# A deeper second attention pipeline, a last weight slab split in quarters, and query matmuls inside the norm's transposes

**Profiler page.** One profiled execution on the slowest core, in us unless ns is written; L12 is line 12 of the kernel. 1 busy time (PEld: TensorE's weight loads), 2 busy tenths in 40 slices (PEclk: granted clock), 3 DMA queues, 4 the chain that ended last, 5 costly groups with the idle time before them and its releaser, 6 DMA issues.

```text
span 1508.5 us, 23679 instructions
## 1 busy us (share of the span) xinstructions
PE 1486.8 (99%) x9345; PEld 1307.4 (87%) x9345; DVE 1059.3 (70%) x1375; ACT 810.5 (54%) x1072; POOL 33.2 (2%) x58
## 2 busy tenths in 40 slices
PE   8999999999999999999999999999999999999998
PEld 8988988888888889998988888888889988888886
DVE  7999766667656576976766567666576966856566
ACT  7887553434444455766544445544456675554443
POOL 2011000000000001000000000000001000000000
PEclk9999999999999999999999999999999999999999
DMA  9423555557455676534645666365775525546652
GB/s 258 140 84 113 173 177 195 195 181 245 160 198 191 195 231 172 154 113 119 217 139 195 194 221 222 114 221 175 240 223 144 168 80 161 180 151 199 205 172 108
DMA packets 207020, 264.92 MB, mean 176 GB/s; under 512 B 14186, under 2 KB 176356, under 8 KB 206948
## 3 DMA queue, kind: packets, MB, share of 16 engines
q1 hardware_dynamic: 206884, 263.91, 54.8%
q10 hardware_dynamic: 64, 0.02, 0.0%
HBM read 262.86 MB, written 1.05 MB: 175 GB/s over the span
## 4 chain that ended last, share of the span: by engine, by line
PE 87%; DVE 3%; ACT 1%; issue 0%; DVEq 0%; ACTq 0%
PE bank L467 46%; PE bank L521 23%; PE bank L525 12%; PE bank L2124 2%; PE bank L2138 1%; PE bank L2153 1%; DVE wl L434 1%; PE bank L882 1%; PE bank L2128 0%; ACT wh L427 0%; PE bank L2155 0%; PE bank L2161 0%; DVE u_parts L956 0%; PE bank L2229 0%; PE bank L2275 0%
## 5 line engine op out<-in xcount | busy, mean ns | idle before, releaser
L434 DVE TENSOR_TENSOR wl<-raw,wh 128x2048 fp32r<-128x2048 f32 (+4 forms) x238 | 516.7, 2186 | 173.1 <-ACT wh L427 171.7
L427 ACT CAST wh<-raw 128x2048 fp32r<-128x2048 f32 (+4 forms) x238 | 428.5, 1814 | 108.0 <-PE bank L467 105.5
L521 PE MATMUL bank<-u_parts,wh 128*128 128x512 f32 x1520 | 380.0, 392 | 0.1
L521 PEld LDWEIGHTS bank<-u_parts,wh 128*128 128x128 f32 x1520 | 276.4, 189 | 52.4 <-issue 0.8
L467 PE MATMUL bank<-u_parts,wh 128*128 128x256 f32 (+1 forms) x1280 | 238.5, 287 | 0.5 <-DVE wl L434 0.4
L525 PEld LDWEIGHTS bank<-u_parts,wl 128*128 128x128 f32 x1520 | 207.4, 190 | 14.8
L525 PE MATMUL bank<-u_parts,wl 128*128 128x256 f32 x1520 | 211.9, 282 | 0.0
L467 PEld LDWEIGHTS bank<-u_parts,wh 128*128 128x128 f32 (+1 forms) x1280 | 197.8, 190 | 2.9 <-issue 1.6
L467 PE MATMUL bank<-u_parts,wl 128*128 128x256 f32 (+1 forms) x640 | 180.6, 282 | 0.0
L467 PE MATMUL bank<-wh,hh 128*128 128x512 f32 x440 | 172.2, 391 | 0.5
L467 PE MATMUL bank<-wl,hh 128*128 128x512 f32 x440 | 171.8, 390 | 0.0
(11 more groups left out here) (385 smaller groups left out, 1784.3 us busy)
## 6 DMA issues: line engine op xcount, KB each, us to landing
raw<-ffn_wg SPq DMA_DIRECT2D x44, 1024.0 KB, 5.3
raw<-ffn_wu SPq DMA_DIRECT2D x44, 1024.0 KB, 5.3
raw<-ffn_wd SPq DMA_DIRECT2D x44, 1024.0 KB, 5.0
raw<-w_ff SPq DMA_DIRECT2D x32, 1024.0 KB, 5.2
raw<-w_in SPq DMA_DIRECT2D x28, 1024.0 KB, 5.5
raw<-w_out SPq DMA_DIRECT2D x12, 1024.0 KB, 5.0
raw<-w_gate SPq DMA_DIRECT2D x8, 1024.0 KB, 5.6
raw<-w_in SPq DMA_DIRECT2D x16, 512.0 KB, 7.3
```

What stands on the lines that cost most here:

```text
L427: ins = act.copy(dst, src)
L434: ins = dve.tensor_tensor(dst, src, upper.bitcast(F32), ALU.subtract)
L521: return pe.matmul(two(bank[b + f]), slab_view(wh, slot, KD, WCOLS)[:, k, f * P:(f + 1) * P], u_parts[:, k, :, :], start=k == 0, stop=Fals ...
```

**Starting point.**

- time, median of 3 runs: 1510.05 us (1510.04 to 1510.14)
- profiled execution: time, span: 1510.26 us, 1508.5 us
- TensorE matmuls busy (PE): 1486.8 us, 99%
- TensorE weight loads (PEld, overlap PE): 1307.4 us, 87%
- VectorE (DVE): 1059.3 us, 70%
- ScalarE (ACT): 810.5 us, 54%
- granted TensorE clock: 0.999 of full speed
- weights and other reads from HBM: 262.86 MB, 175 GB/s over the span

**Task.**

```python
hid = jax.nn.relu(rmsnorm(h, norm_mlp[l]) @ w_ff1[l])     # first block, 4096 wide
h = h + (hid * hid) @ w_ff2[l]
...
# second block, one layer
x = layer_norm(ALPHA * x + 0.5 * swiglu(x, ffn1_wg[l], ffn1_wu[l], ffn1_wd[l]), ln_f1_g[l], ln_f1_b[l])
c_q, c_kv, k_pe, q_n, kv_n, g_n, gate_m, gate_n = jnp.split(x @ w_in, offsets, axis=-1)
...
# 8 heads of latent attention, then for 8 more heads a selected and a window attention each
s = (jnp.einsum('bqhd,bkhd->bhqk', qn, k_nope) + jnp.einsum('bqhd,bkd->bhqk', qp, k_pe)) * scale
s = jnp.where(kpos[None, :] <= qpos[:, None], s, NEG)
p = jax.nn.softmax(s, axis=-1).astype(v.dtype)
o = jnp.einsum('bhqk,bkhd->bqhd', p, v)
...
y = jax.nn.sigmoid(gate_m) * (o_m @ w_proj_mla) + jax.nn.sigmoid(gate_n) * (o_n @ w_proj_nsa)
x = layer_norm(ALPHA * x + y @ w_out, ln_mix_g[l], ln_mix_b[l])
```

**Change tried.** Three places are touched.

- The first feed-forward's last down slab is split in quarters, two before and two behind the second hidden tile; TensorE takes the slab's first use by hidden tile, waiting for single quarters.
- In both layers the two first slabs of the input projection are taken together (`opening_tokens`): matmuls of the second one stand between the two halves of the norm's transposes for the second 128 tokens.
- The second attention's step on TensorE becomes: values of pair s-3, scores of pair s, transposes of pair s-2, both gate quarters. Probabilities get a third pair of buffers; ScalarE and VectorE take the output evictions at the head of a step, and the last steps are woven with the first projection slab, whose second half comes in two tiles.

The diff, without the new semaphore's line and a change of an index in `dve_weigh` that is the same as that in `act_exp`:

```diff
@@ -444,14 +445,16 @@
             if j == 1:
                 ins.then_inc(rounded[slot], 1)
 
-        def dve_split_quarter(dve, n, j):
+        def dve_split_quarter(dve, n, j, part=None):
             _w, _p, slot, u = slabs[n]
             if j == 0:
                 dve.wait_ge(rounded[slot], u + 1)
             words = slab_words(_w, _p)
             c = slice(j * words // 4, (j + 1) * words // 4)
             ins = dve.tensor_tensor(wl[:, slot, c], raw[:, slot, c], wh[:, slot, c].bitcast(F32), ALU.subtract)
-            if j == 3:
+            if part is not None:
+                ins.then_inc(part, 1)
+            elif j == 3:
                 ins.then_inc(split[slot], 1)
 
         def pe_slab(pe, n, more=0):
@@ -485,6 +488,12 @@
                          feats(slab_view(wh, slot, 2, D)[:, k, :], half), feats(slab_view(wl, slot, 2, D)[:, k, :], half), False, False)
             return mm
 
+        def rows_tile(pe, slot, b0, xh, xl, k, tt, half):
+
+            t = slice(tt * P, (tt + 1) * P)
+            return mm3(pe, two(bank[b0 + 2 * tt + half]), xh[:, k, t], xl[:, k, t],
+                       feats(slab_view(wh, slot, 2, D)[:, k, :], half), feats(slab_view(wl, slot, 2, D)[:, k, :], half), False, False)
+
         def rows_pe(pe, slot, b0, xh, xl, k0, j):
 
             for tt in range(NTT):
@@ -498,9 +507,23 @@
             slot_a, *a = wait_a()
             for half in range(2):
                 rows_part(pe, slot_a, b0, *a, 0, half)
-            slot_b, *b = wait_b()
-            for half in range(2):
-                rows_part(pe, slot_b, b0, *b, 0, half).then_inc(tok_half, 1)
+            if j == 2:
+                slot_b, b = slabs[LAST_SLAB[j]][2], (lasth, lastl, 0)
+                for k in range(2):
+                    if k == 1:
+                        wait_b()
+                    for half in range(2):
+                        if k + half < 2:
+                            pe.wait_ge(down_part, 2 * k + half + 1)
+                        else:
+                            pe_slab(pe, LAST_SLAB[j])
+                        mm = rows_tile(pe, slot_b, b0, lasth, lastl, k, 0, half)
+                        if k == 1:
+                            mm.then_inc(tok_half, 1)
+            else:
+                slot_b, *b = wait_b()
+                for half in range(2):
+                    rows_part(pe, slot_b, b0, *b, 0, half).then_inc(tok_half, 1)
             for half in range(2):
                 mm = rows_part(pe, slot_a, b0, *a, 1, half)
             mm.then_inc(used[slot_a], 1)
@@ -735,7 +758,8 @@
                         if f == 0:
                             dve.wait_ge(tile_half, net + 1)
                         else:
-                            between()
+                            for q in range(2):
+                                dve_split_quarter(dve, LAST_SLAB[j], q, down_part)
                             dve.wait_ge(gate_half, i + (ih0 - net))
                         ins = dve.tensor_tensor(gate_z[:, f, :], gate_z[:, f, :], bank[4 + f][:, 0:T], ALU.add)
                         if f == 1:
@@ -758,6 +782,8 @@
                             link(ins)
                         ins = dve.tensor_tensor(lastl[:, f, :], hid[:, f, :], lasth[:, f, :].bitcast(F32), ALU.subtract)
                     ins.then_inc(hid_ready, 1)
+                    dve_split_quarter(dve, LAST_SLAB[j], 2, down_part)
+                    dve_split_quarter(dve, LAST_SLAB[j], 3)
                     return
                 if what == "gate":
                     dve.wait_ge(gate_half, i + (ih0 - net))
@@ -873,10 +899,12 @@
 
             return KD + out_count(j, tt, half)
 
-        def turn_half(pe, j, tt):
+        def turn_half(pe, j, tt, between=None):
 
             y = y_tok if j == 1 else res_tok
             for half in range(2):
+                if half == 1 and between is not None:
+                    between()
                 pe.wait_ge(tok_out, out_count(j, tt, half))
                 for k in range(4 * half, 4 * half + 4):
                     mm = pe.matmul(bank[2 * tt + half][:, (k % 4) * P:(k % 4 + 1) * P], y[:, tt, k * P:(k + 1) * P],
@@ -1125,6 +1153,25 @@
                     mm = mm3(pe, bank[b][:, tt * WCOLS:(tt + 1) * WCOLS], uh[:, k, c], ul[:, k, c], w[:, k, :], v[:, k, :],
                              k == 0, k == KD - 1)
             mm.then_inc(used[slot], 1)
+
+        def opening_tokens(pe, n, j):
+
+            def part(i, tt, ks):
+                slot, c = slabs[n + i][2], slice(tt * P, (tt + 1) * P)
+                w, v = slab_view(wh, slot, KD, WCOLS), slab_view(wl, slot, KD, WCOLS)
+                for k in ks:
+                    if k % 4 == 0 and i == 0:
+                        pe.wait_ge(norm_out, parts_count(j, tt, k // 4))
+                    mm = mm3(pe, bank[5 - i][:, tt * WCOLS:(tt + 1) * WCOLS], uh[:, k, c], ul[:, k, c], w[:, k, :], v[:, k, :],
+                             k == 0, k == KD - 1)
+                return mm
+            pe_slab(pe, n)
+            part(0, 0, range(KD))
+            pe_slab(pe, n + 1)
+            turn_half(pe, j, 1, lambda: part(1, 0, range(3)))
+            part(1, 0, range(3, KD))
+            for i in range(2):
+                part(i, 1, range(KD)).then_inc(used[slabs[n + i][2]], 1)
 
         def pair_tokens(pe, n, b, j):
 
@@ -1705,16 +1752,16 @@
             ffn_pe(pe, N_FFN1, SLABS1, False, 0, 2)
 
 
-        def pe_up_first(pe, n, half):
+        def pe_up_first(pe, n, half, tiles=(0, 1)):
 
             slot = pe_slab(pe, n)
-            for f in (2 * half, 2 * half + 1):
+            for f in [2 * half + i for i in tiles]:
                 for k in range(KS):
                     mm = mm3(pe, bank[half][:, (f % 2) * T:(f % 2 + 1) * T],
                              slab_view(wh, slot, KS, 512)[:, k, f * P:(f + 1) * P],
                              slab_view(wl, slot, KS, 512)[:, k, f * P:(f + 1) * P],
                              bh[:, k, :], bl[:, k, :], f % 2 + k == 0, k == KS - 1)
-            if half == 1:
+            if half == 1 and tiles[-1] == 1:
                 mm.then_inc(used[slot], 1)
 
         def pe_up(pe, n0, r, ready_b, ready_a, free_banks):
@@ -2029,7 +2076,8 @@
         m_sin = small[:, 1344:3392].rearrange("p (a t) -> p a t", a=HEADS)
         ctok = [small[:, 512 + P * i:512 + P * (i + 1)] for i in range(2)]
         late = raw[:, LEAD, :]
-        probs = [flat(hid)[:, 0:ATT], flat(act_out)[:, 0:ATT], late[:, 0:ATT], late[:, ATT:2 * ATT]]
+        probs = [flat(hid)[:, 0:ATT], flat(act_out)[:, 0:ATT], late[:, 0:ATT], late[:, ATT:2 * ATT],
+                 small[:, 2112:2112 + ATT], small[:, 2112 + ATT:2112 + 2 * ATT]]
         probs_t = [flat(stat)[:, 0:ATT], small[:, 768:768 + ATT], late[:, 2 * ATT:3 * ATT], late[:, 3 * ATT:4 * ATT]]
         p_cmp_t = small[0:HEADS * N_CMP, 1344:1344 + T]
         v_blocks = small[0:HEADS * N_CMP, 1600:2112].rearrange("p (h c) -> p h c", h=HPG)
@@ -2135,7 +2183,7 @@
                 if p >= 1:
                     pe.wait_ge(t_taken, n - 1)
                 for q in range(3):
-                    mm = pe.transpose(bank[2 + e][:, q * P:(q + 1) * P], probs[2 * (p % 2) + e][:, q * P:(q + 1) * P], ident[:, :])
+                    mm = pe.transpose(bank[2 + e][:, q * P:(q + 1) * P], probs[2 * (p % 3) + e][:, q * P:(q + 1) * P], ident[:, :])
                 mm.then_inc(t_done, 1)
 
         def pe_values(pe, l, p):
@@ -2169,7 +2217,7 @@
             nj = BIG[("fa", l)]
             ffn_pe(pe, where[("fa", l)], SLABS2, True, SLABS1 + 2 * l * SLABS2, nj)
             n0 = where[("in2", l)]
-            first_tokens(pe, n0, 5, nj)
+            opening_tokens(pe, n0, nj)
             for i in range(6):
                 n = n0 + 1 + i
                 b = 4 + i % 2
@@ -2178,11 +2226,9 @@
                 elif i >= 3:
                     pe.wait_ge(lin2[i % 2], 8 * l + (i - 1) // 2)
                 slot = slabs[n][2]
-                if i == 0:
-                    first_tokens(pe, n, b)
-                elif i != 1:
+                if i > 1:
                     lin_pe(pe, n, b)
-                else:
+                elif i == 1:
                     pe_slab(pe, n)
                     c = C_KPR
                     for k in range(KD):
@@ -2279,29 +2325,21 @@
             pe.wait_ge(m_roped, l + 1)
             pe.wait_ge(km_k, 4 * l + 4)
             pe.wait_ge(km_pe, l + 1)
-            for s in range(NP + 2):
+            for s in range(NP):
                 if s == HEADS // 2:
                     pe.wait_ge(rope_done, NROPE * l + NROPE)
-                if s < NP:
-                    pe_scores(pe, l, s)
-                if s < NS:
-                    i, j = EARLY + s // 2, 2 * (s % 2)
-                    n = where[("gate2", l)] + i
-                    if j == 0:
-                        pe.wait_ge(lin2[i % 2], 8 * l + 4 + i // 2)
-                        pe_slab(pe, n)
-                    lin_quarter(pe, n, 4 + i % 2, j)
-                if s == NP:
```

(71 more changed lines are left out.)

**Estimate beforehand.** TensorE was taken as the bound, busy 1486.8 of 1508.5 us, so only holes and matmul-kind changes could give time. Terms -1.2, -2.2 and -1.0 us summed to -4.4 us, 1505.6 us; range 1503.2 to 1508.2.

**After the run.** New time over old: 1.0047, so close to no change.

The changed kernel took 1517.25 us, median of 5 runs (1517.02 to 1518.02), against 1510.05 us for the kernel before: a ratio of 1.0047, 95% interval 1.0036 to 1.0059. It is slower by 7.2 us where 4.4 us less had been forecast.

The account below looks back on a forecast made before the run.

Parts of the forecast that it names:

- The last down slab of the first feed-forward in quarters: End of first feed-forward: most of TensorE's 1.53 us idle closes, second hidden tile about 1.1 us sooner; -1.2 us.
- Query matmuls inside the norm's transposes: Norm before second block's input projection: nine query matmuls fill a hole nearer 1.0 us; 1.1 us a layer, -2.2 us.
- No step shows a wait; the deeper pipeline only gives slack: Attention: no step was seen to wait, and the deeper pipeline would only add slack; no size given.
- The rival that had been priced, evictions at the head of a step delaying exponentials: Attention: evictions delay exp, next scores wait 0.2 us in 24 steps (4.8 us), giving 1511.5 us; slower overall 0.07.
- One entry into the gate matmuls less per step: Attention: one gate entry fewer per step, 0.08 us x 24 = 1.9 us, partly lost to new neighbours; -1.0 us.

**Why the prediction was wrong.**

Forecast were 1505.6 us (1503.2 to 1508.2) and a gain; measured were 1517.25 us and a loss of 7.2 us. The main cause, shown by runs: ScalarE copies a pair's transposed probabilities behind the exponentials of a later pair, and the value matmuls that need the copies were moved to the head of the next step, where they waited ten times, up to 1.5 us. The attention stages of the two layers went from 82.7 to 88.07 us each, 10.8 us in all. With those copies alone put ahead of the exponentials, and all else of the change left in, the stages took 82.64 us, no wait was left in them and the kernel took 1507.12 us; with the whole attention as before but the two other parts kept it took 1507.14 us.

- **The last down slab of the first feed-forward in quarters, forecast at -1.2 us: right.** TensorE's idle time of 1.53 us there became 0.29 us, and the stage with its norm became 1.21 us shorter.
- **Query matmuls inside the norm's transposes, forecast at -1.1 us a layer: right, a little small.** The hole of 0.79 us between the two fours of transposes is gone, and the way from the transposes to the first scores fell by 1.27 and 1.26 us. Both parts together, with the old attention, brought 3.8 us (1507.14 us against 1510.94 us for the kernel before beside it), where 3.4 us had been forecast.
- **"No step shows a wait; the deeper pipeline only gives slack": this step failed.** It put waits in the new order at nothing and did not look at the link from transposes to values. The way from scores to transposes did gain slack, but the values lost it. Before, a pair's transposes and its values lay 7.7 us apart (transposes at 678.79, copies at 681.92, values at 686.51 us); after, 3.6 us (671.13, 673.48, 674.75 us), with the exponentials of another pair ahead of the copies between them. Where these exponentials came late, as in the next step, the values waited 1.49 us. A pipeline that is called a step deeper was deeper at one link and shallower at the next; the distance had to be counted link by link, with what else stands in the copying engine's order.
- **Each engine works through its order, ready or not.** ScalarE idled 3.15 us for maxima, for the last 1.7 us of them with finished transposes in PSUM, then did 1.6 us of exponentials, and only then the copies. The Trainium skill (PSUM — Partial Sum Buffer, "Engine vs sequencer instructions") says that the queues of ScalarE, VectorE and GpSimd are strict FIFO. The trace agrees: in these 3.15 us no copy passed the exponentials.
- **The wait comes back every two steps, because it lies in a loop.** Exponentials, copies, rounding of half a weight slab, VectorE's splits and weighing (which wait 2.96 us for that rounding), maxima, exponentials, copies, values, next scores: this took 12.6 us for two steps, whatever TensorE had to do in them: 11.1 us of work before in two steps without the compressed values, where the values now waited 1.49 us, and 11.7 us with them, where they waited 0.9 us. Both ends of the copies count. With the values moved to the end of the step alone, the stage of a layer took 85.64 us, and a wait for the exponentials was left; with the rounding ahead of the copies as well, 83.21 us. The loop is read from the starts in the traces, and its forecast failed for one run: with the rounding ahead of the copies but the values at the head, 1516 to 1519.5 us were expected and 1523.89 us measured (90.66 us in the layer at full clock), where, by the starts, a loop closes within each single step.
- **The rival that had been priced, evictions at the head of a step delaying exponentials (1511.5 us), named the right sign and the wrong culprit.** With the evictions left at the head and the copies ahead of the exponentials no wait was left (1507.12 us). With the evictions alone moved behind copies and maxima the kernel took 1526.98 us: the values then waited 14.3 us for the evictions.
- **One entry into the gate matmuls less per step, forecast at -1.0 us for both layers: mis-sized.** With the wait gone, the new order takes 82.64 us against 82.69 us for the old one, 0.05 us a layer. A step without a wait does get shorter: from one start of the scores to the start seven steps on, 39.89 us with the copies first against 40.11 us before, 0.03 us a step. The entry saves 0.08 us, but the transposes now start 0.23 to 0.24 us behind the causal matmuls, where the gate matmuls started 0.20 to 0.21 us behind them. What the steps save, the last steps nearly give back. The diff above does not show these: behind the loop stand values, transposes, the first projection slab's first half, values, transposes, one tile of its second half, values, and its last tile. Up to the first zeroing matmuls, which stand in these last steps, the stage takes 67.78 us against 67.97 us; from there on, with the same number of matmuls, 14.86 us against 14.71 us. That the added changes between kinds of matmul cost this is likely, but no run tried it by itself.
- **Reading the waits.** The ten waits add up to 10.2 us; the stages grew by 10.76 us. The rest is in TensorE's busy time, which reads 0.30 and 0.26 us longer in the two stages for the same matmuls: a little of a wait hides under the modelled end of the matmul ahead. The Trainium skill (Perfetto Trace Analysis, "Tensor Engine Instruction (MATMUL, LD_WEIGHTS)") says that TensorE's end times are estimated. For a loss, lengths between starts are the better measure.

**What to carry to other kernels.**

When a software pipeline is made deeper, write down for each producer and consumer how many microseconds lie between them before and after, and what else stands between in the order of the engine that carries the data; one link may become shorter while the pipeline as a whole becomes longer. Put short work whose input is ready ahead of work that has to wait for another engine: here two copies of about 0.73 us together in each step, moved into idle time of the same engine, took 5.4 us off each of two attention stages (88.07 to 82.64 us). An engine that is idle for four tenths of a stage (ScalarE was busy 51.33 of 88.07 us) can still set the pace when it stands twice in a loop that is longer than the steps it serves.

**What the runs showed of the hardware that was not expected.**

Changing from one kind of matmul to another costs little: about 0.08 us at the entry from bfloat16 causal matmuls or float32 transposes into the three-part gate matmuls (first pair 0.32 us, later pairs 0.24 us), and 0.03 to 0.04 us at the new neighbours, causal matmuls and transposes. Halving the entries in a step was worth 0.03 us of about 5.55 us, so in this loop the order on TensorE is better chosen by what its matmuls have to wait for than by the number of such changes.
